# A hybrid encoder layer: scores open the step, and the attention probabilities are transposed by way of DRAM and VectorE

## The diff under test

In steps 1 to 14 of each layer the probabilities are no longer transposed on TensorE. ScalarE writes them in quarters of the keys (`by_quarter`), VectorE normalises them, ScalarE's queue stores them to DRAM (512 KB) and loads them back in four parts, and VectorE transposes 32x32 blocks into `prT`. The scores move ahead of fill 0 and 1; softmax moves forward on VectorE and ScalarE, `qkr_turn` moves ahead of the two additions to x, `add_blocks` and the late `norm_2` move into the next step behind the maxima, and SyncE's stores and loads of rows (`rows_through`) go behind the fourth ring load in steps 2 to 13. Steps 15 and 16 keep the transposes on TensorE.

```diff
+    probs_rows = [nc.dram_tensor(f"probs_rows{b}", (P, D), F32).ap() for b in range(2)]
...
+        def by_quarter():
+            return pr_flat.rearrange("p (q n c) -> p q n c", q=4, n=8)
...
 # SyncE, a step
                     if s in FACTORED:
                         wait_alone(e, prod_done, prod_of(l, s, 0))
                         load_block((s - 2) * 7 + SLOTS)
-                    if tail: ... hrows store; if front: ... rt load, x load
+                    else:
+                        rows_through()
...
                             load_block((s - 2) * 7 + j + SLOTS)
+                            if j == 3:
+                                rows_through()
...
 # ScalarE, a step
                     if s in FACTORED:
                         partial_columns(s, 0)
-                        partial_columns(s, 1)
-                    if s == 1:
-                        whole_columns(2, 0)
                     if back:
+                        exponentials()
+                        e.drain()
                         if s + 3 < TILES:
                             sumsq_front(s + 3)
+                        if s < TILES - 1:
+                            wait_alone(e, probs_ready, t0)
+                            e.dma_start(probs_rows[o], pr_flat).then_inc(probs_stored, 16)
+                    if s in FACTORED:
+                        partial_columns(s, 1)
+                    if s == 1:
+                        whole_columns(2, 0)
...
                         router_in()
+                    if back and s < TILES - 1:
+                        wait_alone(e, probs_stored, (l * (TILES - 2) + s) * 16)
+                        for k in range(4):
+                            e.dma_start(pr_flat[32 * k:32 * k + 32, :].rearrange("p (g c) -> p g c", g=4),
+                                        probs_rows[o][:, PIECE * k:PIECE * k + PIECE].rearrange("(g s) c -> s g c", g=4)).then_inc(probs_in, 16)
...
                     if back:
-                        e.wait_ge(pe_pT, t0)
-                        for k in range(2):
-                            a(prT[:, k].rearrange("p g n -> p (g n)"), (bC, bD)[k][:, :], ACT.Copy)
-                        e.drain().then_inc(pT_ready, 1)
+                        if s >= TILES - 1:
+                            ... the same, in steps 15 and 16 alone
...
 # VectorE, a step
-                    if front and back:
-                        qk_sums(s)
-                    if s in FACTORED:
-                        finish_columns(s, 0)
-                    if back: ... maxima, then h2T_in, then softmax
+                    if back and s < TILES:
+                        largest()
+                        if s >= LATE:
+                            norm_2(s - 1)
+                        if s % 2 == 0 and s < 13:
+                            add_blocks(s - 1)
+                        if s in FACTORED:
+                            finish_columns(s, 0)
+                        softmax()
+                        if tail:
+                            h2T_in()
+                    if front and back:
+                        qk_sums(s)
...
                         e.drain().then_inc(z_ready, 1)
+                    if back and s < TILES - 1:
+                        e.wait_ge(probs_in, (l * (TILES - 2) + s) * 64)
+                        v.transpose(prT.rearrange("p a g (k s) -> p k (a g) s", k=4), pr_flat)
+                        e.drain().then_inc(pT_ready, 1)
...
                     if back and s < TILES - 1:
+                        if s < TILES - 1:
+                            qkr_turn(s)
                         add_x(s, o, 0)
                         if s == TILES - 2:
                             choose()
                         add_x(s, o, 1)
-                        qkr_turn(s)
-                        if s % 2 and s < 12:
-                            add_blocks(s)
-                        if s + 1 >= LATE:
-                            norm_2(s)
...
 # TensorE, a step
+                    if back and s < TILES:
+                        scores()
                     if s == 0: ...
                     fill(0)
                     fill(1)
-                    if back: ... scores
...
                     fill(5)
-                    if back:
+                    if back and s >= TILES - 1:
                         e.wait_ge(probs_ready, t0)
                         ... eight transposes of pr
```

More of the change, by code:

```diff
@@ L269, in program @@
         probs_at = used["mix"]
-        pr = part("mix", 1024).rearrange("p (a g n) -> p a g n", a=2, g=4)
+        pr_flat = part("mix", 1024)
+        pr = pr_flat.rearrange("p (a g n) -> p a g n", a=2, g=4)
         prT = part("mix", 1024).rearrange("p (a g n) -> p a g n", a=2, g=4)
@@ L335, in program @@
         vw_ready = sem("vw_ready")
+        probs_stored, probs_in = sem("probs_stored"), sem("probs_in")
         pe_oproj, x_new = sem("pe_oproj"), sem("x_new")
@@ L585, in step, with rows_through @@
                         store_x(TILES - 1, 1 - b)
+                    def rows_through():
+                        if tail:
+                            wait_alone(e, h2n_ready, t0 - 1)
+                            if s == TILES:
+                                wait_alone(e, rows0_in, h0 + 16)
+                            e.dma_start(hrows[rows(s - 2), :], h2n if s <= TILES else hq).then_inc(h_stored, 16)
+                        if front:
+                            if tail:
+                                wait_alone(e, rope_ready, t0 - 1)
+                            e.dma_start(rt[b].rearrange("p n h d -> p (n h d)"), rot_d[rows(s), :]).then_inc(rt_full[b], 16)
+                            if s == 0:
+                                load_rest()
+                                wait_alone(e, hT_ready, t0 + 2)
+                                load_pieces(2)
+                                for i in range(4):
+                                    store_made(i)
+                                wait_alone(e, hT_ready, t0 + 3)
+                                load_pieces(3)
+                                for i in range(4, 8):
+                                    store_made(i)
+                                clear()
+                            if tail:
+                                wait_alone(e, x_stored, (t0 - 1) * 16)
+                                load_x(xr[b], xr_full[b], s)
                     if s in FACTORED:
@@ L1003, in step, with exponentials @@
                         a(eg, rows_of(s - 1)[:, RG0:RG0 + RW], ACT.Tanh, scale=0.5).then_inc(tanh_gate, 1)
-                    if s in FACTORED:
-                        partial_columns(s, 0)
-                        partial_columns(s, 1)
-                    if s == 1:
-                        whole_columns(2, 0)
-                    if back:
+                    def exponentials():
                         e.wait_ge(neg_max, t0)
@@ L1014, in step @@
                                 n = 4 * k + g
-                                a(pr[:, k, g], (bC, bD)[k][:, g * P:(g + 1) * P], ACT.Exp, bias=stat[:, 16 + n:17 + n],
-                                  scale=1.0, accum_out=stat[:, 24 + n:25 + n])
-                        a(stat[:, 40:48], stat[:, 32:40], ACT.Exp).then_inc(exp_done, 1)
+                                src = (bC, bD)[k][:, g * P:(g + 1) * P]
+                                if s < TILES - 1:
+                                    dst, src = by_quarter()[:, :, n], src.rearrange("p (q c) -> p q c", q=4)
+                                else:
+                                    dst = pr[:, k, g]
+                                a(dst, src, ACT.Exp, bias=stat[:, 16 + n:17 + n], scale=1.0, accum_out=stat[:, 24 + n:25 + n])
+                        a(stat[:, 40:48], stat[:, 32:40], ACT.Exp).then_inc(exp_done, 1)
+                    if s in FACTORED:
+                        partial_columns(s, 0)
+                    if back:
+                        exponentials()
+                        e.drain()
                         if s + 3 < TILES:
                             sumsq_front(s + 3)
+                        if s < TILES - 1:
[5 more added lines that the diff above has]
+                        whole_columns(2, 0)
                     if s == 1:
@@ L1084, in step @@
                     if back:
-                        e.wait_ge(pe_pT, t0)
-                        for k in range(2):
-                            a(prT[:, k].rearrange("p g n -> p (g n)"), (bC, bD)[k][:, :], ACT.Copy)
-                        e.drain().then_inc(pT_ready, 1)
+                        if s >= TILES - 1:
+                            e.wait_ge(pe_pT, l * 2 + s - TILES + 2)
+                            for k in range(2):
+                                a(prT[:, k].rearrange("p g n -> p (g n)"), (bC, bD)[k][:, :], ACT.Copy)
+                            e.drain().then_inc(pT_ready, 1)
                         if s == TILES:
@@ L1416, in step, with largest @@
                         place(l, TILES - 1, o, bA)
```

(58 more changed lines are left out.)

## The program it belongs to

```
for l in range(2):
    h = rms_norm(x, norm_mix[l])
    q_a, k_a, v_a, u_b, q_c, k_c, v_c, g_c = split(h @ w_in[l])
    y_a = sliding_window_sink_attention(q_a, k_a, v_a, ...)   # softmax over 128 keys and a sink, 8 heads
    y_b = multiscale_pool(u_b, ...)
    y_c = retention(q_c, k_c, v_c, g_c, pos)                  # chunkwise recurrent, rotary phases
    x = x + concat(y_a, y_b, y_c) @ w_out[l]
    x = x + moe_ffn(rms_norm(x), router, ...)                 # top 2 of 32 experts
```

## Where the time went without the edit

| | |
|---|---|
| median of 3 runs | 3048.17 us (3044.84 to 3048.67) |
| profiled execution, its own time | 3045.68 us |
| its span | 3043.9 us |
| TensorE (PE) busy | 2993.3 us, 98% of the span |
| VectorE (DVE) busy | 1441.3 us, 47% |
| ScalarE (ACT) busy | 569.6 us, 19% |
| GpSimd (POOL) busy | 1084.5 us, 36% |
| granted TensorE clock | 0.996 |
| DMA | 856.29 MB, 281 GB/s over the span |

### Its profile

The page is one execution under the profiler, slowest core; times in us unless marked ns, Lnnn a source line. Parts: engine busy times, 40 slices in busy tenths (PEclk is TensorE's granted clock), DMA queues, the critical chain, the costliest instruction groups (busy, mean ns, idle before and its releaser), DMA issues.

```text
span 3043.9 us, 53087 instructions
## 1 busy us (share of the span) xinstructions
PE 2993.3 (98%) x17860; PEld 2126.8 (70%) x17860; DVE 1441.3 (47%) x4206; ACT 569.6 (19%) x1810; POOL 1084.5 (36%) x1370
## 2 busy tenths in 40 slices
PE   9999999999999999999999999999999999999998
PEld 4455555545799999888744455455558999998787
DVE  5577777777322222211155777777673222221211
ACT  2222222212111111101122223222221111111101
POOL 1233233233255555423122332232232555553322
PEclk9999999999999999999999999999999999999999
DMA  8777777764689999999976677767646989999996
GB/s 328 261 247 272 262 239 264 261 228 161 242 293 319 303 332 350 342 354 345 332 267 211 229 265 272 249 247 273 222 173 232 310 297 328 339 332 353 352 352 216
DMA packets 270051, 856.29 MB, mean 281 GB/s; under 512 B 70704, under 2 KB 138288, under 8 KB 210864
## 3 DMA queue, kind: packets, MB, share of 16 engines
q1 hardware_dynamic: 201344, 733.80, 64.8%
q0 software_dynamic: 46112, 77.70, 11.0%
q10 hardware_dynamic: 22320, 41.33, 4.5%
HBM read 738.61 MB, written 115.22 MB: 281 GB/s over the span
## 4 chain that ended last, share of the span: by engine, by line
PE 86%; DVE 6%; DMA 2%; DVEq 2%; issue 2%; ACT 1%; SPq 1%; POOL 0%; ACTq 0%; POOLq 0%
PE bank L2188 32%; PE bank L1882 18%; PE bank L1947 13%; PE bank L2228 9%; PE bank L2218 6%; PE bank L1781 1%; PE bank L1853 1%; PE bank L2083 1%; PE bank L2117 1%; DVE arena L1273 1%; PE bank L2042 1%; DMA wt<-arena 1%; DMA out<-arena 1%; PE bank L1958 0%; ACT arena L1015 0%
## 5 line engine op out<-in xcount | busy, mean ns | idle before, releaser
L2188 PEld LDWEIGHTS bank<-arena,wts 128*128 128x128 f32 x8192 | 983.8, 191 | 18.0 <-issue 18.0
L2188 PE MATMUL bank<-arena,wts 128*128 128x128 f32 (+7 forms) x8192 | 987.9, 283 | 3.7 <-issue 3.7
L1882 PE MATMUL bank<-wts 128*128 128x512 f32 x1056 | 471.6, 598 | 0.7 <-DVE wts L1283 0.4
L1947 PE MATMUL bank<-wts,arena 128*128 128x512 f32 x1024 | 455.3, 597 | 1.5 <-ACT arena L1096 1.5
L1756 DVE TENSOR_TENSOR arena<-arena,bank 128x128 f32<-128x128 f32 (+6 forms) x64 | 19.1, 299 | 903.7 <-ACT arena L1165 903.7
L1882 PEld LDWEIGHTS bank<-wts 128*128 128x128 f32 x1056 | 194.9, 190 | 229.3 <-issue 218.1
L850 POOL DMA_INDIRECT arena<-hrows,arena x288 | 288.7, 1002 | 167.4 <-issue 154.1
L1947 PEld LDWEIGHTS bank<-wts,arena 128*128 128x128 f32 x1024 | 190.1, 191 | 216.8 <-issue 214.7
L740 POOL TENSOR_TENSOR arena<-arena 128x256 f32<-128x256 f32 x32 | 24.9, 779 | 842.6 <-DVEq L1491 842.6
L876 POOL DMA_INDIRECT out<-arena x176 | 275.1, 1563 | 54.3 <-issue 52.4
L2228 PE MATMUL bank<-arena,wts 128*128 128x135 f32 (+6 forms) x2176 | 280.1, 289 | 0.0
(11 more groups left out here) (281 smaller groups left out, 3058.5 us busy)
## 6 DMA issues: line engine op xcount, KB each, us to landing
wts<-in_w_gate SPq DMA_DIRECT2D x128, 1024.0 KB, 8.4
wts<-in_w_up SPq DMA_DIRECT2D x128, 1024.0 KB, 11.1
wts<-in_w_down SPq DMA_DIRECT2D x128, 1024.0 KB, 17.2
wts<-wt SPq DMA_DIRECT2D x96, 1024.0 KB, 5.6
wts<-in_w_in SPq DMA_DIRECT2D x88, 1024.0 KB, 7.4
qkr_rows<-arena ACTq DMA_DIRECT2D x30, 640.0 KB, 3.2
arena<-qkr_rows ACTq DMA_DIRECT2D x120, 160.0 KB, 3.4
hrows<-arena SPq DMA_DIRECT2D x36, 512.0 KB, 3.5
```

The source lines that it names most:

```text
L1882: i = mm(bIP[j in (1, 3, 6)][:, :], own[:, d], ring[k % SLOTS][:, d], start=(d == 0 and j in (0, 1, 3)), stop=(d == 3), skip_group_check=True)
L1947: i = mm(bIP[k][:, :], dT[o][:, d - 4] if d in (4, 5) else mixT[:, d], wout[:, d, 512 * k:512 * k + 512], start=(n == 0), stop=(n == DC - 1))
L2188: return mm(gu_at(f, k, w), lhs, xT[:, d, 0:w], start=start, stop=(d == DC - 1), skip_group_check=True)
```

## A guess before measuring

TensorE was taken to run without gaps in the attention and projection steps, so its instruction chain counts: 24.4 us saved against 34 us of waits, net +9 us, gave 3056 us, range 3030 to 3076.

## Measured

The edit cost 9.1% of the run time.

The kernel with the change takes 3326.51 us (median of 8, 3315.06 to 3331.66), the kernel before 3048.3 us beside it; the ratio is 1.0913 (95% interval 1.0899 to 1.0927). The profiled execution has a span of 3334.6 us, 290.7 us more than before, and a mean granted clock of 0.953.

What follows compares the result with a forecast made beforehand.

Steps and rivals of the forecast that it cites:

- the mechanism forecast: In 12 steps of each layer that also normalise h, the scores wait 1.4 us for q and k from VectorE.
- a longer chain on VectorE: From the end of z, VectorE also runs the new 1.25 us transpose; q and k ready at 581.5, wanted at 580.2.
- the 25 us of products: TensorE work left between the scores and the product with the values, about 25 us, claimed enough for softmax and transfers.
- the saving: Eight transposes of the probabilities, 0.87 us, leave TensorE's chain 28 times, in steps 1 to 14 of both layers: 24.4 us.
- The 34 us of waits for the scores: TensorE waits 1.4 us for q and k in 12 steps of each layer: 24 x 1.4 = 34 us lost.
- The wait that was forecast: At the scores, TensorE waits 1.4 us a step for VectorE's chain to deliver q and k.

## Afterwards

### Why the prediction was wrong: the way through DRAM was taken to fit, and no transfer was priced

The main cause: the probabilities' reload from DRAM lands too late in every step, because it competes with SyncE's weight ring loads and rows for DMA engines that are full at that time. TensorE waits 256.3 us for it in 28 steps, and works at half clock after each long pause. With the new order kept, and the probabilities transposed on TensorE as before, the kernel takes 3061.05 us, 0.5% over the 3045.7 us before; with the way through DRAM, 9.1% over.

- The forecast was 3056 us, 3030 to 3076. The measured time, 3326.51 us, is slower as forecast, but by 278 us instead of 8, and the mechanism forecast (the scores waiting for a longer chain on VectorE) was not the one that cost it. That the direction came out is luck.
- The step that failed is the sentence that the 25 us of products between the scores and the value product are "enough for softmax and transfers". The 25 us are there, but no transfer was priced. In the changed kernel softmax leaves 16.8 us (store issued at 591.55, fill 6, the last products before the value product, done at 608.3), of which the transpose needs 1.3. The store and the reload took 25 us. The nearest rows of before, a store of 640 KB that landed in 3.2 us and four loads of 160 KB that landed in 3.4, came from a quiet stretch (around 570 us SyncE issues nothing from 566.1 to 578.2), and by them the way would have seemed to fit: 3.2 + 1.8 for four issues + 3.4 = 8.4 us, an estimate. In the busy stretch loads of 128 KB landed in 9.3 us in the median, and ScalarE issued them 8.1 us after the store, which itself landed in 4.2. The warning was in the trace of before: DMA busy at 7 tenths on average in the mixing stage, but full (1.01 to 1.03) for the 9 us of a step in which the reload would run.
- That it is competition is shown by the run in which SyncE held its loads until the reload had landed: 3.0 us in the median, the transpose starting directly behind the operation ahead of it on VectorE, and the wait down from 256.3 us in 28 steps to 32.0 in 5. (That run still took 3290.34 us, because the held loads then delayed the rotary rows and the reload of q and k, and the scores waited 185.8 us: the bytes have to go somewhere. No edit that kept the way through DRAM brought the kernel below 3126.41 us.)
- How the competition works is partly shown. Cutting the ring loads' packets from 8 to 2 KB, with the same bytes in four issues for one, took the wait to 111.1 us; moving 1.25 MB of rows away took it to 120.5; one reload in 4 KB packets instead of four in 1 KB packets, to 65.0; issuing the reload 4 us earlier, to 64.0. The first and the second together gave 99.2, hardly less than each alone. So the packets, the backlog, and the 8 us between the store's issue and the reload's, about 4 of which ScalarE lets pass after the store has landed, all count. The trace agrees with the Trainium skill, "DMA: Bandwidth & Descriptors", section "Issuing engines are not separate DMA queues": ScalarE's transfers run on the same 16 engines as SyncE's and interleave with them. The same page, "Queues, rings and completion order", says that an engine goes round between queues packet by packet (its packet is a bundle of descriptors, which need not be what the profile counts as one); the gain from smaller packets on the other queue fits it, and what stayed of the wait shows that it is not the whole account. How much each share is worth was not settled.
- Of the terms of the sum, the saving was right: 28 x 0.87 = 24 us of transposes are gone from TensorE (their group of rows fell from 60.6 to 37.8 us). It is hidden by the lower clock: the output projections took 483.9 instead of 455.3 us and the value products 62.6 instead of 38.1, together 53 us more. So TensorE's busy time rose by 32.6 us and its idle time by 258.1, nearly all of it the wait of 256.3 us; that is the 290.7 us by which the span grew.
- The 34 us of waits for the scores, which the prediction rested on VectorE's longer chain (1.4 us in each of 24 steps), did not appear: 8.8 us in 4 steps. TensorE, late itself and at half clock, reached the scores after VectorE. With the order alone the scores waited 16.0 us, mostly since q and k were late from DRAM. The wait that was forecast shows where the reload is nearly on time: with the reload issued 4 us earlier, the scores of one step waited 1.14 us for VectorE's chain, though q and k were there and VectorE had idled only 0.60 us for the reload. What the chain would cost in all 24 steps with a punctual reload, no run shows.

### What to carry to other kernels

A detour through DRAM costs what it costs at the hour of the step in which it runs: price it from transfers of the same packet size in that stretch, beside the other queues' traffic, not from the median of a transfer that runs in a quiet one (here 3.4 us against 9.3). Before work is moved off a full engine, look at what fills the DMA engines in the stretch in between, stretch by stretch; an average of 7 tenths was full just there. And a wait of some 9 us on TensorE was dearer here than its length, since the work behind it ran at the lower clock.

### What the runs showed of the hardware that was not expected

- The same 512 KB reload in 1 KB packets landed 3.0 us (median) after its issue when SyncE held its loads, and 9.3 us beside ring loads with 8 KB packets; splitting these into 2 KB packets gave 7.8 us.
- Four microseconds of delay in the issue were worth about seven at the end (a wait of 64.0 us against 256.3 over 28 steps). Rows were issued in between (585.65 for the reload, 588.93 for the rows, in one step of that run); that they are the reason fits the run with the rows moved away (120.5 us) and is not shown apart.
- After a pause of 9.5 us TensorE was granted 0.50 of its clock for the next six microseconds of full work, and 0.98 after that. In all 27 steps with a pause of more than 5 us the value products started at about half speed (1.98 us for 16, where 1.09 is usual); the 28 pauses cost about 53 us beyond their own length.
